# A two-layer decoder step: index scores brought forward, one feature tile moved into the attention loop, tiles evicted ahead of the exponential

## The diff under test

In every layer:

- The second slab's first token tile is multiplied ahead of the samples' tile of the first slab. The indexer's queries and keys are turned within that samples' tile, and the scores follow in 8 groups of 3, one after each quarter of a token tile, in place of 6 groups of 4, one after each half.
- The low parts of slabs 1 and 2 are made by VectorE right behind the normalisation, not by GpSimd, and ScalarE rounds both slabs ahead of the first evictions.
- On VectorE the first step on the scan's time constants stands behind the scores, and the rope of keys and samples behind 8 rounds of the choice of keys, not 4.
- 6 feature tiles, not 7, come ahead of the loop beside the 4 among the spreads, and the loop takes 6 tiles, not 5.
- In the loop ScalarE evicts a finished tile ahead of that step's exponential; the rounding of the tile after next stays behind it.

The diff, with the bodies of moved loops left out:

```diff
@@ -361,9 +361,7 @@
...
-        first_lo = x8_turned
-        per_layer[first_lo.num] = 2
-        slab_hi, slab_lo = sem("slab_hi", 5), sem("slab_lo", 3)
+        slab_hi, slab_lo = sem("slab_hi", 5), sem("slab_lo", 5)
...
@@ -441,13 +439,12 @@
...
-        SPREAD_FROM = 7
+        SPREAD_FROM = 6
         PER_TILE = 6 * KC
...
         TAIL_TILES = 2
-        STEP_PRODUCTS = (14, 12, 13, 9, 13, 9, 13, 9, 13, 9, 9)
+        STEP_PRODUCTS = [(16, 16), (16, 12)] + [(12, 12)] * 7 + [(12, 16), (16, 16)]
         LOOP_TILES = SPREAD_FROM + NS * PER_SPREAD // PER_TILE
-        DENSE_STEPS = 11
         TAIL_PRODUCTS = (8, 20, 20, 12, 36)
...
@@ -471,25 +468,27 @@
...
         IDX = [(blk, h) for blk in range(1, QT) for h in range(IH)]
-        IDX_PLACES = [(1, 1, 1), (1, 2, 0), (1, 2, 1), (1, 3, 0), (1, 3, 1), (1, 4, 0)]
-        IDX_AT = {place: range(4 * i, 4 * i + 4) for i, place in enumerate(IDX_PLACES)}
+        TOK_TILES = [(0, t) for t in range(QT)] + [(1, 0), (0, QT)] + [(1, t) for t in range(1, QT + 1)] +             [(2, t) for t in range(QT + 1)]
+        TURN_QI = (0, QT, 0)
+        IDX_PLACES = [(0, QT, 3)] + [(1, 1, q) for q in range(4)] + [(1, 2, q) for q in range(3)]
+        IDX_AT = {place: range(3 * i, 3 * i + 3) for i, place in enumerate(IDX_PLACES)}
...
-            return 2 + g % 2 if g > QT else 7 if g == QT else 2 + g
+            return 2 + g % 2 if g >= QT else 2 + g
...
-        def step_products(j):
-            return STEP_PRODUCTS[j] if 0 <= j < DENSE_STEPS else 0
+        def step_products(j, part):
+            return STEP_PRODUCTS[j][part] if 0 <= j < len(STEP_PRODUCTS) else 0
...
-            first = LOOP_TILES * PER_TILE + sum(2 * step_products(i) for i in range(j)) + part * step_products(j)
-            last = first + step_products(j)
+            first = LOOP_TILES * PER_TILE + sum(sum(STEP_PRODUCTS[i]) for i in range(min(j, len(STEP_PRODUCTS)))) + part * step_products(j, 0)
+            last = first + step_products(j, part)
             return [i for i in range(LOOP_TILES, LAST_TILE) if first < (i + 1) * PER_TILE <= last]
...
@@ -707,9 +706,22 @@
...
-                    g = 0
-                    for s in range(N_TOK):
-                        if s == 1:
+                    starts = [a for a, _, _, _ in tok_pieces[0]]
+                    for k in range(KC):
+                        pe.wait_ge(*past(layer, m_lo_ready, k + 1))
+                        if k in starts:
+                            pe.wait_ge(*past(layer, slab_lo, starts.index(k) + 1))
...
+                    for g, (s, t) in list(enumerate(TOK_TILES))[QT:]:
+                        if (s, t) == (1, 0):
...
@@ -726,48 +738,28 @@
...
                               .then_inc(states_turned, 1)
-                        if s == 0:
-                            starts = [a for a, _, _, _ in tok_pieces[0]]
-                            for k in range(KC):
-                                pe.wait_ge(*past(layer, m_lo_ready, k + 1))
-                                if k in starts:
-                                    pe.wait_ge(*past(layer, first_lo, starts.index(k) + 2))
...
-                            g = QT
-                        for t in range(QT if s == 0 else 0, QT + 1):
-                            m = P if t < QT else NS
-                            to = bank(tok_bank(g))[0:m, 0:tok_w[s]]
-                            if g > QT:
-                                pe.wait_ge(*past(layer, tok_ready, g - 1))
-                            for k in range(KC):
-                                if s and t == 0 and k in [a for a, _, _, _ in tok_pieces[s]]:
-                                    pe.wait_ge(*past(layer, slab_lo, sum(len(p) for p in tok_pieces[1:s]) +
-                                               [a for a, _, _, _ in tok_pieces[s]].index(k) + 1))
...
-                                if k == KC // 2 - 1:
-                                    idx_products((s, t, 0))
-                            last.then_inc(tok_summed, 1)
-                            g += 1
-                            if s == 1 and t == 0:
-                                pe.wait_ge(*past(layer, rope_done, 2))
-                                pe.wait_ge(*past(layer, tok_ready, QT + 1))
-                                turn(tok_qi, 0, bank(4))
-                                turn(tok_qi, 1, bank(5))
-                                turn(ki_four, 0, bank(6))
-                            idx_products((s, t, 1))
+                        m = P if t < QT else NS
+                        to = bank(tok_bank(g))[0:m, 0:tok_w[s]]
+                        pe.wait_ge(*past(layer, tok_ready, g - 1 if g > QT + 1 else g - QT + 1))
+                        for k in range(KC):
+                            if t == 0 and k in [a for a, _, _, _ in tok_pieces[s]]:
+                                pe.wait_ge(*past(layer, slab_lo, sum(len(p) for p in tok_pieces[:s]) +
+                                           [a for a, _, _, _ in tok_pieces[s]].index(k) + 1))
+                            u_k, lo_k = u_hi[:, k, t * P:t * P + m], m_lo[k][:, t * P:t * P + m]
+                            hi, lo = tok_k_of(tw_hi, s, k), tok_k_of(tw_lo, s, k)
...
+                            if k == KC - 1:
+                                last.then_inc(tok_summed, 1)
+                            if k % 2:
+                                if (s, t, k // 2) == TURN_QI:
+                                    pe.wait_ge(*past(layer, rope_done, 2))
+                                    pe.wait_ge(*past(layer, tok_ready, QT))
+                                    turn(tok_qi, 0, bank(4))
+                                    turn(tok_qi, 1, bank(5))
+                                    turn(ki_four, 0, bank(6))
+                                idx_products((s, t, k // 2))
...
@@ -939,7 +931,7 @@
...
                             two_logits(0)
-                        feature_products(step_products(j))
+                        feature_products(step_products(j, 0))
                         if STATES_FROM <= j < STATES_FROM + NS // 2:
...
@@ -1266,7 +1258,9 @@
...
                         act.copy(u_hi[:, k, :], m_scaled[:, k, :]).then_inc(m_hi_ready, 1)
-                    slab_upper(1, 0)
+                    for s in range(1, N_TOK):
+                        for i in range(len(tok_pieces[s])):
+                            slab_upper(s, i)
...
@@ -1291,36 +1285,32 @@
...
                     act.wait_ge(*past(layer, dt_dve, 1))
-                    g = 0
-                    for s in range(N_TOK):
-                        for t in range(QT + 1):
-                            idx_rectified((s, t, 0))
-                            act.wait_ge(*past(layer, tok_summed, g + 1))
-                            m = P if t < QT else NS
-                            out = bank(tok_bank(g))[0:m]
...
-                            last.then_inc(tok_ready, 1)
-                            g += 1
-                            if s == 0 and t < 2:
-                                slab_upper(2, t)
-                            if s == 2 and t == 1:
-                                tile_upper(0)
-                            if s == 1 and t == 0:
+                    for g, (s, t) in enumerate(TOK_TILES):
+                        for place in range(3):
+                            idx_rectified((s, t, place))
+                            if (s, t, place) == TURN_QI:
                                 for j in range(3):
                                     turned_out(j, 4 + j, 4 + j)
-                            idx_rectified((s, t, 1))
+                        act.wait_ge(*past(layer, tok_summed, g + 1))
+                        out = bank(tok_bank(g))
+                        m = P if t < QT else NS
...
+                        last.then_inc(tok_ready, 1)
+                        if s == 2 and t == 1:
+                            tile_upper(0)
+                        idx_rectified((s, t, 3))
...
@@ -1332,17 +1322,20 @@
...
+                    def tile_out(i):
+                        s, c = feat_tiles[i]
+                        act.wait_ge(*past(layer, feat_summed, i + 1))
+                        func = {GG // 2: ACT.Sigmoid, ZG // 2: ACT.Silu}.get(s, ACT.Copy)
+                        act.activation(halves(feat[:, 2 * s + c, :]), pair(tile_bank(i) // 2), func).then_inc(feat_ready, 1)
                     def feature_out(upto):
...
                             i = feat_i[0]
-                            s, c = feat_tiles[i]
                             if i + 2 < len(feat_tiles):
                                 tile_upper(i + 2)
-                            act.wait_ge(*past(layer, feat_summed, i + 1))
-                            func = {GG // 2: ACT.Sigmoid, ZG // 2: ACT.Silu}.get(s, ACT.Copy)
-                            act.activation(halves(feat[:, 2 * s + c, :]), pair(tile_bank(i) // 2), func).then_inc(feat_ready, 1)
+                            tile_out(i)
                             feat_i[0] += 1
...
@@ -1417,6 +1410,9 @@
...
```

(90 more changed lines are left out.)

## What the kernel has to compute

```python
for l in range(DEPTH):                      # 2 layers, 512 prompt tokens and 8 samples, D_MODEL 1024
    u = rms_norm(x, g_pre_mix)
    q, k, v, qi, ki, wi, bx, gb, gc, glu, zg, xbc, dt = split(u @ w_in)
    q, k, qi, ki = rope(q), rope(k), rope(qi), rope(ki)
    # A: sparse attention; an indexer of 8 heads picks 128 keys for each prompt query
    s = einsum('bqhd,bsd->bqhs', qi, ki) * 32 ** -0.5
    score = einsum('bqhs,bqh->bqs', relu(s), wi * 8 ** -0.5)
    idx = top_k(where(kpos <= qpos, score, -inf), topk)
    y_a = softmax(q @ k[idx]) @ v[idx]      # the samples: the same over 256 cached keys each
    # B, C, D: causal convolutions and a state-space scan on the other columns of w_in
    x = x + rms_norm(concat([y_a, y_b, y_c, y_d]) @ w_out, g_post_mix)
    h = rms_norm(x, g_pre_ffn)
    x = x + rms_norm((silu(h @ ffn_gate) * (h @ ffn_up)) @ ffn_down, g_post_ffn)
```

## Baseline

| | before |
|---|---|
| time, median of 3 | 1467.91 us (1467.59 to 1468.53) |
| profiled execution, its own time | 1465.05 us |
| its span in the trace | 1463.3 us |
| PE busy | 1368.9 us (94%) |
| DVE busy | 1017.8 us (70%) |
| ACT busy | 652.4 us (45%) |
| POOL busy | 184.2 us (13%) |
| chain that ended last | PE 80%; DVE 14%; ACT 3%; issue 2% |

### Its profile

The page is one execution under the profiler, slowest core; times in us unless marked ns, Lnnn a source line. Parts: engine busy times, 40 slices in busy tenths (PEclk is TensorE's granted clock), DMA queues, the critical chain, the costliest instruction groups (busy, mean ns, idle before and its releaser), DMA issues.

```text
span 1463.3 us, 29326 instructions
## 1 busy us (share of the span) xinstructions
PE 1368.9 (94%) x11014; PEld 1267.0 (87%) x11014; DVE 1017.8 (70%) x2141; ACT 652.4 (45%) x1202; POOL 184.2 (13%) x132
## 2 busy tenths in 40 slices
PE   5999979997999999999879998899979999999997
PEld 5789865787999999999767997648979999999996
DVE  5489898744899999322366898987259999982223
ACT  4443335444556666322244422445344665653222
POOL 0334312021000000001030442121100000000000
PEclk9999989998999999999979999999989999999998
DMA  7443231221523333433254333212223233335321
GB/s 267 123 126 101 66 94 61 93 72 44 159 73 108 107 101 101 155 91 98 95 165 127 100 84 94 66 69 82 88 81 108 88 114 102 100 97 160 88 88 59
DMA packets 223892, 149.85 MB, mean 102 GB/s; under 512 B 13650, under 2 KB 218810, under 8 KB 222758
## 3 DMA queue, kind: packets, MB, share of 16 engines
q1 hardware_dynamic: 221174, 141.09, 32.4%
q0 software_dynamic: 2624, 7.48, 1.4%
HBM read 128.92 MB, written 16.03 MB: 99 GB/s over the span
## 4 chain that ended last, share of the span: by engine, by line
PE 80%; DVE 14%; ACT 3%; issue 2%; SPq 1%; DMA 0%; POOL 0%; DVEq 0%; ACTq 0%
PE PS L684 29%; PE PS L1149 24%; PE PS L785 11%; PE PS L756 2%; PE PS L757 2%; PE PS L758 2%; PE PS L912 1%; DVE side L2016 1%; DVE x L2281 1%; PE PS L663 1%; PE PS L700 1%; PE PS L739 1%; PE PS L740 1%; PE PS L741 1%; DVE arena L1768 1%
## 5 line engine op out<-in xcount | busy, mean ns | idle before, releaser
L1149 PE MATMUL PS<-b_hi,a_hi 128*128 128x260 f32 x1008 | 286.2, 284 | 3.0 <-DVE last_lo L2364 2.2
L1149 PE MATMUL PS<-b_lo,a_hi 128*128 128x260 f32 x1008 | 284.4, 282 | 0.0
L2169 DVE TENSOR_TENSOR w_lo<-ring,w_hi 128x640 fp32r<-128x640 f32 (+2 forms) x88 | 87.5, 995 | 242.4 <-ACT w_hi L1403 242.1
L1149 PEld LDWEIGHTS PS<-b_hi,a_hi 128*128 128x128 f32 x1008 | 189.9, 188 | 4.5 <-DVE last_lo L2364 2.7
L1149 PEld LDWEIGHTS PS<-b_lo,a_hi 128*128 128x128 f32 x1008 | 190.3, 189 | 0.0
L1403 ACT CAST w_hi<-ring 128x1024 fp32r<-128x1024 f32 (+2 forms) x92 | 80.1, 871 | 234.3 <-PE PS L684 234.3
L785 PE MATMUL PS<-u_hi,w_hi 128*128 128x260 f32 x576 | 123.4, 296 | 13.6 <-ACT hid L1345 13.6
L684 PE MATMUL PS<-hid_hi,w_lo 128*128 128x260 f32 x656 | 132.3, 283 | 0.0
L684 PE MATMUL PS<-hid_hi,w_hi 128*128 128x260 f32 x656 | 132.1, 283 | 0.0
L684 PE MATMUL PS<-hid_lo,w_hi 128*128 128x260 f32 x656 | 131.9, 283 | 0.0
L1149 PE MATMUL PS<-b_hi,s_lo 128*128 128x260 f32 x432 | 122.1, 283 | 0.0
(11 more groups left out here) (401 smaller groups left out, 3329.1 us busy)
## 6 DMA issues: line engine op xcount, KB each, us to landing
ring<-in_ffn_gate SPq DMA_DIRECT2D x44, 512.0 KB, 3.7
ring<-in_ffn_up SPq DMA_DIRECT2D x44, 512.0 KB, 3.7
ring<-in_w_in SPq DMA_DIRECT2D x36, 512.0 KB, 3.6
ring<-in_ffn_down SPq DMA_DIRECT2D x32, 384.0 KB, 3.4
ring<-in_ffn_down SPq DMA_DIRECT2D x32, 320.0 KB, 3.0
x_store<-x SPq DMA_DIRECT2D x4, 2080.0 KB
x<-x_store SPq DMA_DIRECT2D x4, 2080.0 KB, 8.3
ring<-in_w_out SPq DMA_DIRECT2D x16, 512.0 KB, 4.2
```

What stands on the lines that cost most here:

```text
L1149: ins = pe.matmul(bank(ACC[up][to])[:, 0:HALF], w[:, k, :], b[:, k, :], start=(start and k == 0 and w is whi and b is bhi), stop=(k == KC ...
L2169: dve.tensor_tensor(w_lo[part % 2][:, 0:n, :], raw[part % 4][:, 0:n, :], w_hi[part % 2][:, 0:n, :].bitcast(F32), ALU.subtract).then_inc(pa ...
```

## A guess before measuring

TensorE was taken as the limit up to the attention loop, VectorE within it. Two layers at 6.2 us give 12.4 us, less some for waits of the tighter scores: 1456 us, range 1449 to 1464.

## Measured

The edit hardly moved the run time (-0.39%).

The changed kernel takes 1462.02 us (median of 7 runs, 1457.97 to 1464.45), the kernel before 1467.59 us (7 runs): a ratio of 0.9961, 95% interval 0.9952 to 0.9970. The gain is 5.6 us, where 11.6 us was forecast. The profiled executions lie closer together (1463.75 us after, 1465.05 us before), so what the two traces differ by is less than what the medians do.

A forecast was written before the change was run, and what follows sets the result against it.

The forecast's parts named there:

- VectorE must win over 6 us up to the spreads: Before the loop: VectorE must gain over 6 us to be ready for earlier spreads; some 11 us was forecast.
- the loop begins 6.2 us earlier: Entry into the attention loop: moving one feature tile lets TensorE reach the spreads, and the loop begin, 6.2 us earlier.
- the loop itself keeps its length: Attention loop: the moved 6.2 us of feature products fit into TensorE's 11.0 us of idle time.
- worth little: In the loop: tiles evicted ahead of the exponential spare TensorE waits, with little gain where VectorE is the limit.
- The strongest way to the other side: Loop: exponential behind evictions holds VectorE up 0.6 us in 11 dense steps, 13 us in two layers; slower 0.06.
- Waits of the tighter scores: Ahead of the loop, at the earlier scores: VectorE may hold TensorE up by 1 us a layer.

## Review

### Why the prediction was right in its direction and twice too large

**The main cause of the gain** is the feature tile moved from ahead of the attention loop into TensorE's idle time in it, together with a VectorE that was made ready for it (it chooses the prompt's keys earlier). Each alone is worth nothing: with the tile put back and all else changed the kernel took 1468.6 us (ratio 1.0005, 0.9997 to 1.0014), and with the tile alone moved it took 1469.0 us (1.0012, 1.0001 to 1.0022). Both together give 0.9961 (0.9952 to 0.9970), 1462.0 us. **The main cause of what is missing** of the 11.6 us forecast is TensorE's clock: 6.9 us in the trace, behind one wait in the loop.

**Right: VectorE must win over 6 us up to the spreads, and does.** Counted from the start of normalisation it ended the choice of keys 9.8 us earlier (134.7 - 23.8 = 110.9 us against 143.6 - 22.9 = 120.7 us). The rope step that ran beside GpSimd's subtraction fell from 4.29 to 0.43 us. The Trainium skill, GPSIMD Engine Reference, section 1 (Specifications), says that GpSimd's interfaces to SBUF are shared with VectorE and contended with instructions that have two SBUF inputs; the trace agrees, with these two durations.

**Nearly right: the loop begins 6.2 us earlier.** The first spread, and with it the loop, came 5.3 us earlier in the first layer and 4.5 us in the second, 9.8 us in place of 12.4 us. The tile was priced with the filling of each group of products; 48 products in a row are worth 5.8 us (28.83 us for 240). The way from the first feature product to the first spread became only 5.3 us shorter in each layer; TensorE now waits 0.2 us a layer for a low part from GpSimd, whose stores come later because the rope does. The other 0.8 us are the tighter scores in the second layer, below.

**Wrong: "the loop itself keeps its length".** The step that failed is that the moved 6.2 us simply fit into TensorE's 11.0 us of idle time. Up to the wait for the twelfth head's probabilities this held: that wait ends 5.8 and 4.2 us earlier in the two layers. But the idle time also decides where the granted clock is low. TensorE now stands idle for 3.6 and 2.6 us in that wait (0.9 and 0.7 us before), and behind it TensorE itself is the limit, at a clock of 0.50 (1.2 GHz in place of 2.4 GHz) for up to 12 us. The work from the end of that wait to the end of the second group of the scan's spread states took 15.5 and 11.1 us in the two layers, 9.9 us in the kernel before, where the low stretch lay 5 us earlier under VectorE's pace. That is 6.9 us. With 22 products that nothing reads in that idle time the same work took 9.9 us in both layers, and the kernel 1458.4 us (0.9934, 0.9921 to 0.9946). That is 3.7 us less than the changed kernel's 1462.0 us, and 4.6 us less than the 1462.9 us that it took when it was run again, although TensorE had more to do. So the clock took most of the 6.0 us that were missing. The Trainium skill, TensorE: Matmul & The Clock Gate, part 1 (The HAM clock gate), says that a gate in front of the array halves its clock by how busy the engine has been; the trace agrees, with 0.50 behind the idle time and 1.00 once that time was filled.

**Wrong in size: the evictions ahead of the exponential are "worth little".** They removed 13.6 us of TensorE's waits, as said, and those waits lay where VectorE was the limit. But idle time gathered into one piece ahead of the part that TensorE limits. With the exponential ahead again and the tile still moved that wait was 0.7 and 0.8 us, and the kernel took 1459.6 us (0.9949, 0.9935 to 0.9962), about 3 us less than with the change as it is. The intervals of the two overlap at their edges, so this size is likely rather than sure; that the work behind the wait took 9.9 us in both layers is read from the trace. The wait does not need the tile: with the tile put back and the evictions left ahead it was 3.3 and 2.4 us, and the work behind it took 12.1 and 11.3 us. Nor does it need the evictions: with only the tile moved it was 1.3 us in the first layer and 3.3 us in the second, with 9.9 and 14.5 us behind it. So part of why each half of the change was worth nothing is this same clock, 3.6 and 4.6 us in those two traces; what either would give without it was not run.

**The strongest way to the other side** was an exponential held up behind evictions, by 0.6 us a step. It didn't come: with the evictions ahead, the twelfth head's probabilities were ready 5.8 and 4.2 us earlier than in the kernel before, and with the exponential ahead only 3.1 and 3.6 us.

**Waits of the tighter scores** were put at up to 1 us a layer. From the first token product to the first feature product it was 71.4 us before and after in the first layer, and 71.8 and 72.6 us in the second. Of the 9.8 us gained at the entry of the two loops and the 6.9 us lost behind the wait the medians show 5.6 us of gain and not 2.9 us. The two traces themselves differ by 1.3 us in time: the profiled execution of the kernel before was 2.5 us faster than its median, that of the changed kernel 1.7 us slower. What stays open: the idle products were not run in the kernel before, and which of VectorE's three preparations (low parts, scores, rope) is needed was not taken apart.

### What to carry to other kernels

Work moved into idle time of TensorE pays only if the other engine of that hand-over is ready too, so move both or neither. And ask where the idle time goes: here 2.6 to 3.6 us of it in one piece, just ahead of work that TensorE limits, cost 6.9 us in clock, while a low clock where VectorE was the limit cost nothing that the trace shows. To test this, put products that nobody reads into the gap; here the kernel became about 4 us faster.

### What the runs showed of the hardware that was not expected

- TensorE faster by doing more: 44 products that nothing reads, 5.7 us busy, made the kernel about 4 us faster than the same kernel without them.
- Behind an idle time of 2.6 us the next three transposes took 0.90 us, not 0.55 us as at full clock, in both profiles of the changed kernel. With the tile alone moved they still took 0.55 us behind 3.29 us of idle time, and the products after them were slow (sixteen in 3.11 us, 1.92 us at full clock). So the length of the idle time does not tell by itself where the slow clock begins.
- The index scores have 32 rows each, and four of them that use different rows of the array cost about as much time as three. The two kernels' groups of TensorE products, over both layers, kernel before first:

```profile
L700 PE MATMUL PS<-arena 32*128 32x512 f32 x32 | 5.8, 640 | 0.0
L700 PE MATMUL PS<-arena 32*128 32x384 f32 x32 | 3.9, 533 | 0.0
L700 PE MATMUL PS<-arena 32*128 32x256 f32 x32 | 2.9, 426 | 0.0
```

```profile
L699 PE MATMUL PS<-arena 32*128 32x384 f32 x32 | 7.3, 533 | 0.0
L699 PE MATMUL PS<-arena 32*128 32x512 f32 x32 | 6.8, 640 | 0.0
L699 PE MATMUL PS<-arena 32*128 32x256 f32 x32 | 4.2, 426 | 0.0
```

The same products of the same length each, 640, 533 and 426 ns, fill 18.3 us in 16 groups of three and 12.6 us in 12 groups of four, 1.14 and 1.05 us a group. What groups of four would give in the changed kernel was not run.
